# Gate input turned three blocks ahead, first softmax queries and scores moved into the last slots of the linear attention

## What was changed

The gate input of block k+3 is transposed and copied in slot k, behind the values and the scaling of block k+1. Both query projections of the softmax attention's block 0 are made in slot 6, their transposes in slot 7, and the scores of step 0 in slot 7 ahead of `outputs(7)`. The query projection 0 and its transposes use bank 6 instead of 7, and the gated columns of blocks 6 and 7 are transposed into bank 6. The gated columns of block 7 are transposed in step 1 of the softmax attention, and the slot T of the loop is gone.

```diff
+        def q_bank(i, q):
+            return 6 if i == 0 and q == 0 else 7
+        def mixed_bank(t):
+            return 1 if t < T - 2 else 6
...  ScalarE
             for k in range(-2, T):
                 if k == T - 1:
-                    q_half(0, 0)
+                    for q in range(2):
+                        qt_half(0, q)
...
-                if k == T - 1:
-                    q_half(0, 1)
...
                 if k + 2 < T:
                     key_query_out(k + 2)
+                if k == T - 2:
+                    for q in range(2):
+                        q_half(0, q)
                 if k >= 0:
                     n_a = o_stats(k)
...
-            for q in range(2):
-                qt_half(0, q)
...
-            act.wait_ge(mix_copied, T)
             for s in range(len(STEPS) + LAG):
...
+                if s == 2:
+                    act.wait_ge(mix_copied, T)
...  VectorE
-            for k in range(-2, T + 1):
-                if k + 2 < T:
-                    gate_input(k + 2)
+            gate_input(0)
+            for k in range(-2, T):
...
                 if 0 <= k + 1 < T:
                     n_d = scaled(k + 1)
+                if k + 3 < T:
+                    gate_input(k + 3)
                 if 0 <= k < T:
                     state_next(k)
-                if 1 <= k:
+                if 1 <= k < T - 1:
                     gla_mixed(k - 1)
...
+            n_d = largest_scores(0)
+            gla_mixed(T - 2)
+            gate_out(T - 1)
             for s in range(len(STEPS) + 5):
...
-                if s < len(STEPS):
+                if 0 < s < len(STEPS):
                     n_d = largest_scores(s)
...
                 if s == 1:
+                    gla_mixed(T - 1)
                     dve.wait_ge(S_out, 32)
...  TensorE
             def gated_columns(t):
...
+                if t == T - 2:
+                    pe.wait_ge(qt_copied, 1)
+                if t == T - 1:
+                    pe.wait_ge(mix_copied, T - 1)
...
             def q_proj(i, q):
...
+                elif q == 0:
+                    pe.wait_ge(uq_in, 16)
+                    pe.wait_ge(k_copied, 2 * T)
+                else:
+                    pe.wait_ge(e_ready, 5 * T)
...
-            for k in range(-2, T + 1):
-                if k == T - 1:
-                    pe.wait_ge(e_ready, 5 * T)
-                    pe.wait_ge(uq_in, 16)
-                    q_proj(0, 0)
-                if k == T:
-                    for q in range(2):
-                        q_transpose(0, q)
-                if k + 2 < T:
-                    gate_rows(k + 2)
+            gate_rows(0)
+            for k in range(-2, T):
...
                 if k == T - 1:
-                    q_proj(0, 1)
+                    for q in range(2):
+                        q_transpose(0, q)
                 if 0 <= k < T:
                     near_products(k, range(4, 6))
                     far_products(k)
...
+                if k == T - 2:
+                    q_proj(0, 0)
                 if 0 <= k + 1 < T:
                     latent_values(k + 1)
+                if k + 3 < T:
+                    gate_rows(k + 3)
                 if 1 <= k:
                     gated_columns(k - 1)
+                if k == T - 2:
+                    q_proj(0, 1)
+                if k == T - 1:
+                    pe.wait_ge(kr_in, 16 * T)
+                    head_scores(0)
                 if 0 <= k < T:
                     outputs(k)
...
-            pe.wait_ge(mix_copied, T)
             pe.wait_ge(S_ready, 2 * T)
-            pe.wait_ge(k_copied, 2 * T)
-            pe.wait_ge(v_copied, T)
-            pe.wait_ge(kr_in, 16 * T)
...
-                if s < len(STEPS):
+                if 0 < s < len(STEPS):
                     head_scores(s)
...
+                    if s == 1:
+                        gated_columns(T - 1)
...
+                if s == LAG:
+                    pe.wait_ge(mix_copied, T)
```

More of the change, by code:

```diff
@@ L1030, in q_half @@
                     act.wait_ge(qt_done, 2 * i)
-                nc.scalar.activation(q_tok[:, 384 * q:384 * q + 384], banks[:, 7, 0:384], ACT.Copy, scale=MLA_SCALE).then_inc(qp_copied, 1)
+                nc.scalar.activation(q_tok[:, 384 * q:384 * q + 384], banks[:, q_bank(i, q), 0:384], ACT.Copy, scale=MLA_SCALE).then_inc(qp_copied, 1)
             def qt_half(i, q):
@@ L1036, in qt_half @@
                     act.wait_ge(sc_done, first_step(i - 1))
-                nc.scalar.activation(QTb[i % 2][:, 4 * q:4 * q + 4, :], banks[0:QK, 7, :].rearrange("p (h s) -> p h s", h=4),
+                nc.scalar.activation(QTb[i % 2][:, 4 * q:4 * q + 4, :], banks[0:QK, q_bank(i, q), :].rearrange("p (h s) -> p h s", h=4),
                                      ACT.Copy).then_inc(qt_copied, 1)
@@ L1410, in gla_mixed @@
                 dve.wait_ge(gated_T, t + 1)
-                nc.vector.tensor_tensor(mixT[:, 4:8, P * t:P * t + P], banks[:, 1, :].rearrange("p (h s) -> p h s", h=4),
+                nc.vector.tensor_tensor(mixT[:, 4:8, P * t:P * t + P], banks[:, mixed_bank(t), :].rearrange("p (h s) -> p h s", h=4),
                                         gain[:].unsqueeze(2).to_broadcast([P, GH, P]), ALU.mult).then_inc(mix_copied, 1)
-            for k in range(-2, T + 1):
-                if k + 2 < T:
-                    gate_input(k + 2)
+            gate_input(0)
+            for k in range(-2, T):
                 if 1 <= k:
@@ L1937, in gated_columns @@
                     pe.wait_ge(e_ready, 5 * (t + 2) + 4)
+                if t == T - 2:
+                    pe.wait_ge(qt_copied, 1)
+                if t == T - 1:
+                    pe.wait_ge(mix_copied, T - 1)
                 for h in range(GH):
-                    last = nc.tensor.transpose(banks[:, 1, P * h:P * h + P], gated[:, P * h:P * h + P], ident[:])
+                    last = nc.tensor.transpose(banks[:, mixed_bank(t), P * h:P * h + P], gated[:, P * h:P * h + P], ident[:])
                 last.then_inc(gated_T, 1)
             def q_proj(i, q):
-                if i > 0 or q > 0:
+                if i > 0:
                     pe.wait_ge(qp_copied, 2 * i + q)
-                if i > 0:
                     pe.wait_ge(qt_copied, 2 * i)
                     pe.wait_ge(gt_copied, i)
+                elif q == 0:
[3 more added lines that the diff above has]
+                    pe.wait_ge(e_ready, 5 * T)
                 for k in range(2):
-                    last = nc.tensor.matmul(banks[:, 7, 0:384], z[:, i, P * k:P * k + P], w_uq[:, k, 384 * q:384 * q + 384],
+                    last = nc.tensor.matmul(banks[:, q_bank(i, q), 0:384], z[:, i, P * k:P * k + P], w_uq[:, k, 384 * q:384 * q + 384],
                                             start=(k == 0), stop=(k == 1))
@@ L1954, in q_transpose, with head_scores @@
                 pe.wait_ge(q_roped, i + 1)
-                if q > 0:
+                if i > 0 and q > 0:
                     pe.wait_ge(qt_copied, 2 * i + q)
                 for h in range(4):
-                    last = nc.tensor.transpose(banks[0:QK, 7, P * h:P * h + P], q_tok[:, QK * (4 * q + h):QK * (4 * q + h) + QK], ident[:])
+                    last = nc.tensor.transpose(banks[0:QK, q_bank(i, q), P * h:P * h + P], q_tok[:, QK * (4 * q + h):QK * (4 * q + h) + QK], ident[:])
                 last.then_inc(qt_done, 1)
-            for k in range(-2, T + 1):
-                if k == T - 1:
-                    pe.wait_ge(e_ready, 5 * T)
-                    pe.wait_ge(uq_in, 16)
-                    q_proj(0, 0)
-                if k == T:
-                    for q in range(2):
-                        q_transpose(0, q)
-                if k + 2 < T:
-                    gate_rows(k + 2)
+            def head_scores(s):
+                i, heads = STEPS[s]
+                w = P * (i + 1)
+                pe.wait_ge(qt_copied, 2 * i + 2)
+                if s >= 2:
+                    pe.wait_ge(p_ready, s - 1)
+                for u, h in enumerate(heads):
+                    for n0 in range(0, w, 512):
+                        n1 = min(w, n0 + 512)
+                        last = nc.tensor.matmul(score_of(s, u)[:, n0:n1], QTb[i % 2][:, h, :], KTh[:, h, n0:n1],
+                                                start=True, stop=True)
+                last.then_inc(sc_done, 1)
+            gate_rows(0)
+            for k in range(-2, T):
                 if 0 <= k + 1 < T:
@@ L2096, in gate_columns_transposed @@
                 last.then_inc(gt_done, 1)
[L2098 to L2110, removed]
             def weights_turned(r):
```

## What the kernel has to compute

```python
z = (x * (1 + scale) + shift) @ w_in
cq, ckv, kr, g_mla, gq, gk, gv, glr, g_gla = split(z)
q = (rms_norm(cq) @ w_uq).reshape(B, S, 8, 64 + 32)      # the last 32 of each head rotated
k_nope, v = ckv @ w_uk, ckv @ w_uv
mla_o = causal_softmax((q_nope @ k_nope.T + q_rope @ kr.T) * scale) @ v
log_a = log_sigmoid(glr @ w_gate_up + b_gate) / 16       # forget gate, per key dimension
# linear attention, per chunk; b = cumsum(log_a)
o = (q * exp(b)) @ state + sum_j (q_i * k_j * exp(b_i - b_j)) v_j
state = exp(b_last) * state + (k * exp(b_last - b)).T @ v
gla = rms_norm(o) * silu(g_gla)
out = concat(mla_o * silu(g_mla), gla) @ w_out
y = layer_norm(alpha * x + gate * out)
```

## Where the time went without the edit

| what | value |
|---|---|
| three runs | 831.97, 836.21, 838.24 us |
| profiled execution, own time | 833.83 us |
| profiled execution, span | 832.0 us |
| mean granted TensorE clock | 0.947 |
| TensorE matmul busy | 747.3 us, 90% of the span |
| VectorE busy | 377.0 us, 45% |
| ScalarE busy | 316.9 us, 38% |
| GpSimd busy | 93.5 us, 11% |
| chain that ended last, share of TensorE | 76% |
| chain that ended last, share of VectorE and of ScalarE | 8%, 4% |

### Its profile

How to read it: one execution, slowest core, us unless ns; L and a number is a source line. 1 busy time by engine, 2 the same in 40 slices (tenths; PEclk the granted TensorE clock), 3 DMA queues, 4 the chain that set the end, 5 groups by cost and what they waited for, 6 DMA issues and landing times.

```text
span 832.0 us, 16933 instructions
## 1 busy us (share of the span) xinstructions
PE 747.3 (90%) x7069; PEld 564.7 (68%) x7069; DVE 377.0 (45%) x782; ACT 316.9 (38%) x753; POOL 93.5 (11%) x113
## 2 busy tenths in 40 slices
PE   2699999999999899998798998999977999699994
PEld 1387777777789777676555666767666887277883
DVE  0350250200110056875447465656632334298886
ACT  2162531213121257664346444566642333601110
POOL 0000000000000111010221202103022330102220
PEclk9799999999999979998789999999997999799997
DMA  9972200203010200000001000103029772102222
GB/s 326 414 269 101 100 1 17 85 0 83 1 51 1 64 14 14 9 14 9 8 3 40 12 2 17 36 1 127 2 96 397 261 262 86 53 28 102 101 94 82
DMA packets 31396, 70.29 MB, mean 84 GB/s; under 512 B 6306, under 2 KB 20731, under 8 KB 28252
## 3 DMA queue, kind: packets, MB, share of 16 engines
q1 hardware_dynamic: 27130, 47.73, 17.0%
q0 software_dynamic: 3584, 20.97, 6.8%
q10 hardware_dynamic: 610, 0.55, 0.2%
HBM read 62.26 MB, written 6.07 MB: 82 GB/s over the span
## 4 chain that ended last, share of the span: by engine, by line
PE 76%; DVE 8%; DMA 4%; ACT 4%; issue 3%; another core or an unknown queue 2%; SPq 2%; POOL 1%; DVEq 0%; ACTq 0%; POOLq 0%
PE banks L1791 26%; PE banks L2311 8%; PE banks L2108 8%; PE banks L2011 4%; PE banks L2120 3%; DMA s_x<-in_x_prompt 3%; PE banks L1949 3%; PE banks L2188 2%; PE banks L1894 2%; DVE s_w_out_lo L1670 1%; PE banks L1870 1%; DMA s_z<-in_cache_k_rope,s_idx 1%; PE banks L1832 1%; PE banks L2225 1%
## 5 line engine op out<-in xcount | busy, mean ns | idle before, releaser
L922 ACT ACTIVATE s_z<-banks 128x506 f32<-128x506 f32 (+3 forms) x48 | 24.4, 513 | 161.5 <-PE banks L1791 161.5
L2311 PE MATMUL banks<-s_out_parts 128*128 128x512 f32 x256 | 80.8, 395 | 4.0 <-DVE s_w_out_lo L1670 2.9
L1791 PE MATMUL banks<-s_w_parts,s_h_a 128*128 128x256 f32 (+3 forms) x352 | 79.9, 327 | 0.3 <-DVE s_h_a L1275 0.3
L1791 PE MATMUL banks<-s_w_parts,s_h_b 128*128 128x256 f32 (+3 forms) x352 | 79.6, 327 | 0.0
L1791 PE MATMUL banks<-s_z_r,s_h_a 128*128 128x506 f32 (+2 forms) x224 | 72.9, 391 | 0.0
L1791 PE MATMUL banks<-s_z_r,s_h_b 128*128 128x506 f32 (+2 forms) x224 | 72.8, 390 | 0.0
L1303 DVE COPY s_front<-banks 128x506 f32<-128x506 f32 (+3 forms) x6 | 3.5, 589 | 139.3 <-PE banks L1757 139.3
L1133 ACT ACTIVATE s_z<-banks 128x512 f32<-128x512 f32 (+1 forms) x88 | 41.3, 517 | 66.0 <-PE banks L2120 65.9
L2311 PEld LDWEIGHTS banks<-s_out_parts 128*128 128x128 f32 x256 | 48.6, 190 | 16.9 <-issue 4.3
L1791 PEld LDWEIGHTS banks<-s_w_parts,s_h_b 128*128 128x128 f32 x352 | 52.7, 189 | 7.5 <-issue 1.5
L1791 PEld LDWEIGHTS banks<-s_w_parts,s_h_a 128*128 128x128 f32 x352 | 52.8, 189 | 7.2 <-issue 2.1
(11 more groups left out here) (340 smaller groups left out, 1337.3 us busy)
## 6 DMA issues: line engine op xcount, KB each, us to landing
s_z<-in_w_ada SPq DMA_DIRECT2D x8, 1024.0 KB, 19.2
s_x<-in_x_prompt SPq DMA_DIRECT2D x8, 512.0 KB, 21.7
s_z<-in_w_ada SPq DMA_DIRECT2D x1, 4096.0 KB, 15.9
s_kt<-in_w_out SPq DMA_DIRECT2D x1, 4096.0 KB, 24.5
s_temps<-in_x_prompt SPq DMA_DIRECT2D x8, 512.0 KB
out_y_prompt<-s_temps SPq DMA_DIRECT2D x8, 512.0 KB
s_temps<-in_w_in SPq DMA_DIRECT2D x2, 2024.0 KB, 7.8
s_temps<-in_w_in SPq DMA_DIRECT2D x2, 1024.0 KB, 5.5
```

Of the source, the lines that this page charges most:

```text
L922: nc.scalar.activation(z[:, t, EDGES[c]:EDGES[c + 1]], banks[:, t % 6, 0:n], func).then_inc(proj_copied, 1)
L1791: last = nc.tensor.matmul(banks[:, t % 6, 0:EDGES[c + 1] - EDGES[c]], h_[half][:, k, n0:n0 + P], w_[c][:, k, :], start=(k == 0 and n == 0) ...
L2311: last = nc.tensor.matmul(banks[:, 2 * u + q, :], m_[u][:, k, :], w_[:, k, 512 * q:512 * q + 512], start=(k == 0 and n == 0), stop=(k == K ...
```

## Expected

It took TensorE's waits between slots and VectorE's row behind the last block as the bound. Terms +0.6 +1.5 +0.9 -3.8 +0.7 gave -0.1 us, plus a possible clock gain: 835.0 us, range 829.5 to 839.5.

## Measured

Run time went up by 0.95%.

| what | before | after |
|---|---|---|
| median of 20 runs each | 832.50 us (828.44 to 840.84) | 843.76 us (834.03 to 846.14) |
| ratio, 95% interval | | 1.0095 (1.0063 to 1.0127) |
| profiled execution, own time | 833.83 us | 844.23 us |
| profiled execution, span | 832.0 us | 842.4 us |
| TensorE matmul busy | 747.3 us | 751.1 us |

The kernel became about 1% slower, some 8 us by the ratio. Its 20 runs fall in two groups: eight from 834.0 to 838.8 us at a mean granted clock of 0.951 to 0.958, twelve from 841.4 to 846.1 us at 0.941 to 0.948. Ratios in this document leave out runs that took over 1.5% longer than the fastest run of the same kernel, which drops one of the twelve with the samples' norms ahead and the two longest of the twelve in the last experiment.

A forecast was written before the change was run, and what follows sets the result against it.

The forecast's parts named there:

- The early gate input is worth nothing for the near products: Where linear-attention slots meet: near products still wait for ScalarE's copy of the values, so the early gate input gains nothing.
- The moved transpose costs 0.1 us a slot: Small gate transpose, moved from a TensorE hole into its busy stretch: about 0.1 us a slot over six slots, +0.6 us.
- The first query projection costs 1.5 us, the second nothing, the query transposes 0.9 us: Last slots: first projection leaves a hole, +1.5 us; second moves between busy places, 0; eight transposes precede near products, +0.9 us.
- The first scores: Last slot: they fit under VectorE's merging of the near blocks, 0 us.
- The way from the last block to the next projection shortens by 3.8 us: Behind the last block: 7.97 us shrinks to VectorE's work in a row, some 4.2 us with gaps, -3.8 us.
- The last block's columns inside step 1 of the softmax attention give back 0.7 us: Step 1: the columns, transposed and copied there, sit ahead of the samples' norms, +0.7 us.
- TensorE may keep its clock, worth up to 1.4 us: Projection after the last block's wait: 2.90 us at half speed against 1.49; less idle time ahead may save up to 1.4 us.
- The way to a slower kernel that I named: Last blocks: longer slots cost TensorE its clock, VectorE's row gets no shorter: +3.7 and some 3 us half-speed, 843 us; slower chance 0.04.

The follow-up runs named there:

- the last experiment: Queries and first scores moved, gate input as before, norms ahead of the last scaled columns, GpSimd waiting for block 6's columns; against the kernel before: 832.66 us, ratio 0.9966.

## Review

### Why the prediction was wrong

I forecast no measurable change, 835.0 us; the kernel became 0.95% slower (0.63 to 1.27%), 843.76 us against 832.50. The three runs from which I reckoned had a median of 836.21 us, 3.7 above that of twenty.

**The main cause.** Two things that the change does cost about the same. The small gate transpose at another place in TensorE's instruction stream makes a hole of 1.71 us in slot 1, with half-speed work behind it: with the gate input alone moved the kernel took 0.46% longer (0.17 to 0.75%). With only VectorE's copy moved and TensorE's order kept the hole was gone; the time, 0.25% longer (-0.05 to 0.55%), isn't clear of either, so it is the trace that shows this. And the queries' part writes the last block's scaled columns so late that VectorE's norms of the samples and GpSimd's rotation of block 1's queries wait behind them. TensorE then stands 3.12 us for the norms where it stood 1.46; the rotation holds it up only once the norms no longer do. With the queries alone moved the kernel took 0.57% longer (0.25 to 0.89%), and with both waits taken away the loss was gone: 0.34% less than before (0.02 to 0.67%) without its two longest runs, 0.2% less and not clear of the scatter with them. Up to step 4 of the softmax attention the profile of the changed kernel is 4.9 us late; the further 6.4 us that it loses among blocks 4 and 5, at half clock, came in one of its two profiles.

**The early gate input is worth nothing for the near products.** Right. I read that ScalarE's copy of the values ends last. From the end of the state products to the near products it was 2.34 us before, with the gate input alone moved, and with only VectorE's copy moved.

**The moved transpose costs 0.1 us a slot.** This is the first step that failed. Away from slot 1 the size was about right: the four slots from block 1 to block 5 took 50.34 us and not 50.08 (50.3 to 51.1 in four profiles with the transpose moved, 49.8 to 50.4 in four without). What I left out is where the instruction then stands. The profile after has block 1's state products 4.05 us further from block 0's than the profile before. With the same early copy but TensorE's order left alone there was no hole. The fetch of one packet of TensorE's instructions that comes behind matmul 1823 and not behind 1731 is in each of the four traces that have the hole and in none of the four that lack it. The hole ends 2.4 to 2.7 us after that fetch begins, always at the same matmul. Why the fetch shifts when one small transpose moves was not tried and stays open.

**The first query projection costs 1.5 us, the second nothing, the query transposes 0.9 us.** Nearly right as a sum, 2.4 us: the profile lost 2.0 us in slot 6 and 0.65 in slot 7. The shares fell otherwise. Slot 6 took both projections, 1.29 us each, and had 3.4 us less half clock than before; slot 7 gave up the second projection (1.49 us) for the transposes, which took 1.87 us at half speed. The sizes vary: in five profiles with the queries moved slot 6 took 16.0 to 19.0 us, in three without 15.5 to 15.8; slot 7 took 10.8 to 11.0 us against 10.4. The first scores cost nothing, as forecast: from the near products to the last block's outputs it was 2.8 us before and after.

**The way from the last block to the next projection shortens by 3.8 us.** Right: 7.97 us became 3.81, 4.2 us less. VectorE's operations in a row are what is left there, as I summed them.

**The last block's columns inside step 1 of the softmax attention give back 0.7 us.** This is the second step that failed. I counted the one VectorE operation, 0.7 us, and not what it waits for. It needs TensorE's transposes, and these stand behind a projection of 2.35 us in TensorE's order. From the mask on the scores of the second pair of heads (step 1) to that of the third (step 2) it was 5.09 us before and 8.07 after, 3.0 us more. With the norms put ahead of that operation it was 4.64 us, and then TensorE stood 2.85 us for GpSimd, whose clearing of buffers, ahead of its rotation, waits for the same columns; that wait I had not looked at.

**TensorE may keep its clock, worth up to 1.4 us.** At the projection that I meant it held in this profile: 1.78 us and not 2.90, 1.1 us gained. For the whole run it failed, with the other sign. The mean granted clock (1.00 is 2.4 GHz, half clock 1.2 GHz) of the runs was 0.954 for the kernel before (29 runs) and 0.948 for the kernel after (20 runs), and within the kernel after the time follows it: from 834 us at 0.958 to 846 us at 0.941. A straight line through each kernel's runs gives, at a clock of 0.950, 834.7 us before and 839.9 us after (the two sets of runs were taken apart, so this is rough). So some 5 us of the difference of the means (8.1 us) stand at equal clock, and 3 us go with the lower clock; the lines have different slopes, and read at 0.954 or 0.948 the part at equal clock is 4 or 6 us. The same line gives 837.0 us for the gate input alone and 837.5 for the queries alone; for the queries with both waits taken away it gives 834.9 against 834.5 for the kernel before beside it, level. A line can't say which of clock and time leads the other; that the clock falls for lack of work is argued from the traces, and shown only in slot 1, where it falls with the hole and stays full without it.

In the profiled execution the half clock is easy to see. Two stretches of 6.8 us among blocks 4 and 5 cost 6.4 us of chain, and in a second profile of the same kernel they are missing. The Trainium skill, TensorE: Matmul & The Clock Gate, Terms, puts the penalty at about the throttled time times one minus the ratio, here half. An estimate by that rule is 6.8 us for the 13.7 us at half clock, and the trace agrees with 6.4.

The way to a slower kernel that I named was longer slots in which TensorE stands and loses its clock once more, and no gain behind the last block: 843 us. That it met the time was luck. The clock was lost, but behind a hole that no longer slot made, and the gain behind the last block was there and was largely given back one step later.

### What to carry to other kernels

When an operation is moved later, list everything that waits for its semaphore on every engine, and for each what the operation itself must wait for in its own engine's order; here 0.7 us of work made step 1 3.0 us longer through VectorE, and behind that wait lay a second of 2.9 us through GpSimd, seen only when the first was gone. A hole on an engine is worth filling only with work that would otherwise stand where that engine is busy: here a projection moved out of a 2.3 us hole into a full slot cost about its whole length. And after any change to the order of a stream of many tiny matmuls, look for holes with no releaser among them, since one can appear a slot away from the edit.

### What the runs showed of the hardware

- A TensorE hole of 1.2 to 1.9 us with no engine to blame lies among the 32-column near products, where the fetch of a 16 KB instruction packet begins late. The kernel before has it in slots 0 and 6 (1.24 and 1.33 us), the change in slots 0, 1 and 6. In all eight profiles each such hole lies behind the same matmul (the 1613th, 1866th or 3257th), and that hole ends 2.4 to 2.9 us after the fetch began. With only VectorE's copy moved, slot 0 had none in its one profile, and there too the fetch came at another matmul (1485, not 1552).
- The same wait can cost a clock in one kernel and none in another. Behind the scores of block 4's head 4 TensorE waits 1.78 us for GpSimd in both kernels; before, the granted clock stays at 1.00 from 500 to 530 us, after, it is 0.66 and 0.75 from 510 to 530 us.
- Executions of one binary differ by 12 us (834.0 to 846.1) with their mean granted clock (0.958 to 0.941), and nothing else on record tells them apart. A single profile of such a kernel can show a 6 us loss that the next one lacks, so a loss read from one trace should be looked for in a second. The Trainium skill, TensorE: Matmul & The Clock Gate, Part 1: The HAM clock gate, describes a gate that holds the clock down by default and lets it up with activity. The traces agree in that in slot 1 the clock falls with a hole of 1.71 us, 0.3 us after it begins, and the eight key matmuls behind it take 2.00 us that take 1.09 at full clock.
